# Router logits taken from raw residual rows, with layer norm's mean and deviation put on the 36 logit columns

### What is the reference?

```python
h = layer_norm_2(DEEPNORM_ALPHA * h + mix, ln1_g, ln1_b)
t = h.reshape(b * l, d)
group_probs = softmax(t @ router_group_w + router_group_b)            # 4 groups
g_idx = argmax(group_probs); g_prob = max(group_probs)
exp_logits = einsum("td,gde->tge", t, router_expert_w) + router_expert_b   # 4 x 8 experts
sel_logits = take_along_axis(exp_logits, g_idx)
top_logit, top_idx = top_k(sel_logits, 2)
top_w = softmax(top_logit) * g_prob
...
y = y + (silu(t @ w_gate) * (t @ w_up) * combine) @ w_down             # 32 experts
h = layer_norm_2(DEEPNORM_ALPHA * h + y, ln2_g, ln2_b)
```

### Which lines change?

Router products are made on rows that are transposed before they are normalised. The norm's gain and bias are folded into the router weights by GpSimd (`rw_gain`, 36 columns with gain, 36 with bias), their column sums are made by one product with ones, and VectorE puts mean and deviation on the 36 columns of logits (`router_logits`). Tile 1's normalising and affine rows, formerly one operation and two, are two fused operations, the second of which stands inside the choice of experts. GpSimd's affine on tile 0 now waits for the normalised row. The branch for crowded experts makes its own `hT`. A number of semaphores are merged elsewhere, with the same order of waits.

```diff
 def out_proj:   (TensorE, w_out2)
                         if t == 1 and half == 1:
-                            transposes(norm, 0, 1)
+                            turn_raw(0, 0, 4, 0)
+                            turn_raw(0, 4, KD, 1)
+                            pe.wait_ge(S.rt_w, 1)
+                            mm(psum[:, 3, 0:72], C("ones"), rw_sum, start=True, stop=True).then_inc(S.lg_mm, 1)
...
+            def turn_raw(t, k0, k1, bank):
+                pe.wait_ge(S.raw_x, 2 * t + k0 // 4 + 1)
+                for k in range(k0, k1):
+                    last = nc.tensor.transpose(psum[:, bank, (k - k0) * P:(k - k0 + 1) * P], X[:, t, k * P:(k + 1) * P],
+                                               C("ident"))
+                last.then_inc(S.xn_tr, 1)
...
 def pe_experts:   (TensorE)
-            pe.wait_ge(S.in_rt, 32)
-            pe.wait_ge(S.hT0, 3)
-            for t in range(T):
-                if t == 1:
-                    transposes(5, 1)
-                    keep_warm(4, 1)
-                    pe.wait_ge(S.hT, 6)
-                for k in range(KD):
-                    last = mm(psum[:, 5, 36 * t:36 * t + 36], hT[:, k, tok(t)], Rw[:, k, :],
+            def router(t, k0, k1):
+                for k in range(k0, k1):
+                    last = mm(psum[:, 5 - t, 0:36], hT[:, k, tok(t)], rw_gain[:, k, 0:36],
                               start=(k == 0), stop=(k == KD - 1))
-            last.then_inc(S.lg_mm, 1)
-            keep_warm(6, 3)
+                return last
+            turn_raw(1, 0, 4, 2)
+            pe.wait_ge(S.raw_ev, 2)
+            router(0, 0, 4)
+            turn_raw(1, 4, 6, 3)
+            turn_raw(1, 6, KD, 0)
+            router(0, 4, KD).then_inc(S.lg_mm, 1)
+            pe.wait_ge(S.raw_ev, 3)
+            router(1, 0, 4)
+            pe.wait_ge(S.raw_ev, 4)
+            router(1, 4, 6)
+            pe.wait_ge(S.raw_ev, 5)
+            router(1, 6, KD).then_inc(S.lg_mm, 1)
+            keep_warm(6, 5)
...
 def act_second:   (ScalarE)
-            for t in range(T):
-                ln_sqrt(5, t)
-                act.wait_ge(S.xn_tr, tr_count(4, t))
-                for k in range(4 * t, KD):
-                    last = sc.activation(hT[:, k, tok(t)], psum[:, 2 * t + k // 4, (k % 4) * P:(k % 4 + 1) * P],
-                                         ACT.Identity, bias=V("b3", k, k + 1), scale=V("g3", k, k + 1))
-                last.then_inc(S.hT if t else S.hT0, 1)
+            def raw_out(n, t, k0, k1, bank):
+                act.wait_ge(S.xn_tr, 6 + n)
+                sc.copy(hT[:, k0:k1, tok(t)], psum[:, bank, 0:(k1 - k0) * P].rearrange("p (k n) -> p k n", n=P))\
+                    .then_inc(S.raw_ev, 1)
+            ln_sqrt(5, 0)
+            raw_out(1, 0, 0, 4, 0)
+            raw_out(2, 0, 4, KD, 1)
+            raw_out(3, 1, 0, 4, 2)
+            raw_out(4, 1, 4, 6, 3)
+            raw_out(5, 1, 6, KD, 0)
+            ln_sqrt(5, 1)
...
 def dve_second:   (VectorE)
-            for t in range(T):
-                residual(t, None, proj_wait("w_out2", 10))
-                normalise(5, t)
-            to_hT(4, V("g3"), V("b3"))
+            def raw_half(t, half):
+                y_wait(t, half)
+                half_residual(t, half, b_(4 + 2 * t + half)).then_inc(S.raw_x, 1)
+                dve.wait_ge(S.raw_x, 2 * t + half + 1)
+                return v.bn_stats(stat[:, t, half, :], X[:, t, half * 512:(half + 1) * 512])
+            def raw_moments(t):
+                v.bn_aggr(mv[:, t, :], stat[:, t, :, :].rearrange("p n s -> p (n s)")).then_inc(S.ln_v, 1)
+            def router_logits(t):
+                dve.wait_ge(S.lg_mm, t + 2)
+                dve.wait_ge(S.ln_v, ln_count(5, t))
+                link(v.scalar_tensor_tensor(centred, rt_rows[:, 0:36], mv[:, t, 0:1], psum[:, 5 - t, 0:36],
+                                            ALU.mult, ALU.add))
+                v.scalar_tensor_tensor(every[:, NG * t:NG * t + NG, :].rearrange("p g e -> p (g e)"), centred[:, NG:36],
+                                       rstd[:, t:t + 1], rt_rows[:, 36 + NG:72], ALU.mult, ALU.add)
+                return v.scalar_tensor_tensor(lg[:, t, :], centred[:, 0:NG], rstd[:, t:t + 1], rt_rows[:, 36:36 + NG],
+                                              ALU.mult, ALU.add)
+            y_wait = proj_wait("w_out2", 10)
+            raw_half(0, 0)
+            link(raw_half(0, 1))
+            raw_moments(0)
+            last = raw_half(1, 0)
+            dve.wait_ge(S.ln_s, ln_count(5, 0))
+            link(v.reciprocal(rstd[:, 0:1], sd[:, 0:1]))
+            dve.wait_ge(S.xn_tr, 8)
+            v.tensor_scalar(X[:, 0, :], X[:, 0, :], mv[:, 0, 0:1], rstd[:, 0:1], ALU.subtract, ALU.mult)\
+                .then_inc(S.xn, 1)
+            dve.wait_ge(S.in_rt, 32)
+            dve.wait_ge(S.lg_mm, 1)
+            v.tensor_scalar(rt_rows[:, 0:36], psum[:, 3, 0:36], -1.0, None, ALU.mult)
+            link(v.tensor_tensor(rt_rows[:, 36:72], psum[:, 3, 36:72], rb, ALU.add))
+            link(raw_half(1, 1))
+            raw_moments(1)
+            link(router_logits(0))
+            dve.wait_ge(S.ln_s, ln_count(5, 1))
+            link(v.reciprocal(rstd[:, 1:2], sd[:, 1:2]))
+            dve.wait_ge(S.xn_tr, 11)
             dve.wait_ge(S.in_row0, 48)
-            link(v.tensor_tensor(X[:, 1, :], X[:, 1, :], rowB[:, 0, 0, :], ALU.mult))
-            v.tensor_tensor(X[:, 1, :], X[:, 1, :], rowB[:, 0, 1, :], ALU.add).then_inc(S.afv, 1)
+            v.scalar_tensor_tensor(X[:, 1, :], X[:, 1, :], mv[:, 1, 0:1], rowB[:, 0, 0, :], ALU.subtract, ALU.mult).then_inc(S.xn, 1)
+            link(router_logits(1))
             dve_experts(dve, v, link, chain, residual, normalise)
...
 def dve_experts:   (VectorE)
-            dve.wait_ge(S.lg_mm, 1)
-            dve.wait_ge(S.in_rt, 32)
-            logits = psum[:, 5, 0:72].rearrange("p (t n) -> p t n", t=T)
-            v.tensor_tensor(lg, logits[:, :, 0:NG], rb[:, 0:NG].unsqueeze(1).broadcast_to([P, T, NG]), ALU.add)
-            link(v.tensor_tensor(every.rearrange("p (t g) e -> p t (g e)", t=T), logits[:, :, NG:36],
-                                 rb[:, NG:36].unsqueeze(1).broadcast_to([P, T, NE]), ALU.add))
...
             v.tensor_reduce(dl, m2.rearrange("p (t g) o -> p t (g o)", t=T), AX, ALU.add).then_inc(S.rt_x, 1)
-            dve.wait_ge(S.lg_mm, 2)
+            v.scalar_tensor_tensor(X[:, 1, :], X[:, 1, :], rstd[:, 1:2], rowB[:, 0, 1, :], ALU.mult, ALU.add)\
+                .then_inc(S.afv, 1)
+            dve.wait_ge(S.lg_mm, 4)
...
 def pool_tail:   (GpSimd)
+            pool.wait_ge(S.in_rt, 32)
+            for n, name in enumerate(("g3", "b3")):
+                last = nc.gpsimd.tensor_tensor(rw_gain[:, :, 36 * n:36 * n + 36], Rw,
+                                               V(name).unsqueeze(2).broadcast_to([P, KD, 36]), ALU.mult)
+            link(last)
+            link(nc.gpsimd.tensor_tensor(rw_part, rw_gain[:, 0:4, :], rw_gain[:, 4:KD, :], ALU.add))
+            link(nc.gpsimd.tensor_tensor(rw_part[:, 0:2, :], rw_part[:, 0:2, :], rw_part[:, 2:4, :], ALU.add))
+            nc.gpsimd.tensor_tensor(rw_sum, rw_part[:, 0, :], rw_part[:, 1, :], ALU.add).then_inc(S.rt_w, 1)
             pool.wait_ge(S.in_row0, 48)
-            pool.wait_ge(S.xn_tr, tr_count(4, 0))
+            pool.wait_ge(S.xn, xn_count(5, 0))
...
 SyncE, ahead of the first load that needs perm:
                     sp.wait_ge(S.perm, 1)
                     sp.wait_ge(S.affine, 4)
+                    sp.wait_ge(S.afv, 1)
```

More of the change, by code:

```diff
@@ L196, in build @@
             in_pos in_mla hT0 silu_c xn xn_tr affine hT mod1 mod2 pj_mm pj_ev_a pj_ev_v
[L197 to L200, removed]
+            qn_tr uq_mm rot_tr knope kn_ev sc sm ex nm
+            p_tr p_ev pv_mm mix_ev rqk_tr rqkT rs_mm sT ret rg_mm uq_ev cb_mm ro_mm
+            rg_s gated gt_mm gtB ff_mm ff_rl ff_sq ff_st y2_mm out_done dve act pool
+            ln_s ln_v in_meta meta_v meta_s meta_n hk in_dn g2_mm g2_ev conv cvs
             ba_mm ba_ev sq nsq nr nrmd side_ev br_mm mg mgd z1 zc afv zl zk zm za zw zo zov lg_mm cmb
@@ L203, in build @@
             gram ab rd_mm rd_v rd_a u_mm uv landed8 s_mm sv vn_mm vn_v o_mm o_v os orv on on_tr
-            mod_ev flag sel xg xgv sct yv yh idx hrow xr0 landed9 perm entries
+            mod_ev flag sel xg xgv sct yv yh idx hrow xr0 landed9 perm entries raw_x raw_ev rt_w att_a att_v
             """.split()
@@ L488, in act_side, with pe_second @@
             ins.then_inc(S.side_ev, 1)
-        def pe_second(pe, mm, transposes, out_proj, keep_warm):
+        def pe_second(pe, mm, transposes, turn_raw, out_proj, keep_warm):
             tr = nc.tensor.transpose
@@ L828, in pe_second @@
                 branch(1, m, psum[:, ZB[m // 2], m % 2 * NT:(m % 2 + 1) * NT], osT)
-            out_proj("w_out2", mrg, 5, S.mgd)
-            pe_experts(pe, mm, transposes, keep_warm)
+            out_proj("w_out2", mrg, S.mgd)
+            pe_experts(pe, mm, turn_raw, keep_warm)
```

(120 more changed lines are left out.)

### What does the profiler show before the change?

The page is one execution under the profiler, slowest core; times in us unless marked ns, Lnnn a source line. Parts: engine busy times, 40 slices in busy tenths (PEclk is TensorE's granted clock), DMA queues, the critical chain, the costliest instruction groups (busy, mean ns, idle before and its releaser), DMA issues.

```text
span 915.8 us, 11949 instructions
## 1 busy us (share of the span) xinstructions
PE 876.0 (96%) x4900; PEld 543.7 (59%) x4900; DVE 360.9 (39%) x834; ACT 176.7 (19%) x364; POOL 90.9 (10%) x90
## 2 busy tenths in 40 slices
PE   6999899999999999999999999999999999999984
PEld 3446756766667764688878878577455333333331
DVE  5646816433223338464276311662255111101014
ACT  4126612100000000421341211350021111101001
POOL 0045303301011110300000000000020000000000
PEclk9999999999999999999999999999999999999999
DMA  9998857543334446034253123102988999999993
GB/s 371 430 420 307 325 233 299 207 183 150 129 129 161 193 193 240 1 103 172 92 200 151 31 82 111 74 8 92 379 355 299 371 403 425 418 423 422 420 414 121
DMA packets 24669, 218.40 MB, mean 238 GB/s; under 512 B 3657, under 2 KB 3937, under 8 KB 10018
## 3 DMA queue, kind: packets, MB, share of 16 engines
q1 hardware_dynamic: 21330, 205.76, 56.4%
q0 software_dynamic: 3280, 11.82, 3.5%
HBM read 218.75 MB, written 2.10 MB: 241 GB/s over the span
## 4 chain that ended last, share of the span: by engine, by line
PE 79%; DVE 7%; DMA 6%; SPq 3%; ACT 2%; issue 2%; DVEq 0%; POOLq 0%; ACTq 0%
PE psum L2402 12%; PE psum L2424 9%; PE psum L524 8%; PE psum L477 6%; PE psum L1428 6%; PE psum L2190 4%; DMA scr<-in_gates 4%; PE psum L2383 3%; PE psum L2162 3%; PE psum L786 3%; PE psum L1483 3%; PE psum L1452 3%; DMA ring<-in_stream 2%; PE psum L2134 2%; PE psum L604 2%
## 5 line engine op out<-in xcount | busy, mean ns | idle before, releaser
L2402 PE MATMUL psum<-hT,ring 128*128 128x256 f32 x512 | 115.4, 379 | 1.1 <-issue 1.1
L2402 PEld LDWEIGHTS psum<-hT,ring 128*128 128x128 f32 x512 | 97.1, 190 | 26.7 <-issue 14.2
L524 PE MATMUL psum<-hT,ring 128*128 128x272 f32 (+2 forms) x320 | 72.7, 388 | 0.0
L524 PEld LDWEIGHTS psum<-hT,ring 128*128 128x128 f32 x320 | 60.6, 190 | 11.3 <-issue 0.4
L477 PE MATMUL psum<-hT,ring 128*128 128x256 f32 x256 | 59.8, 391 | 0.0
L2424 PE MATMUL psum<-scr 128*128 128x512 f32 x128 | 59.5, 592 | 0.0
L2863 DVE TENSOR_TENSOR scr<-ring 128x512 f32<-128x512 f32 x16 | 11.1, 692 | 121.6 <-PE psum L2424 121.6
L1428 PE MATMUL psum<-ring,hT 128*32 128x512 f32 (+1 forms) x240 | 56.7, 594 | 2.1 <-DMA scr<-in_gates 2.0
L2190 PE MATMUL psum<-ring,hT 128*128 128x512 f32 (+1 forms) x128 | 53.1, 574 | 2.2 <-ACT hT L2495 2.1
L477 PEld LDWEIGHTS psum<-hT,ring 128*128 128x128 f32 x256 | 48.9, 194 | 7.3 <-issue 0.2
L1428 PE MATMUL psum<-scr,hT 128*64 128x512 f32 (+1 forms) x192 | 51.8, 615 | 1.1 <-issue 1.1
(11 more groups left out here) (562 smaller groups left out, 1252.1 us busy)
## 6 DMA issues: line engine op xcount, KB each, us to landing
ring<-in_stream SPq DMA_DIRECT2D x54, 2048.0 KB, 10.2
ring<-in_gates SPq DMA_DIRECT2D x9, 2048.0 KB, 22.7
ring<-in_downs SPq DMA_DIRECT2D x14, 1024.0 KB, 21.1
scr<-in_gates SPq DMA_DIRECT2D x6, 2048.0 KB, 26.0
scr<-in_gates SPq DMA_DIRECT2D x8, 1024.0 KB, 25.1
scr<-in_downs SPq DMA_DIRECT2D x8, 1024.0 KB, 15.9
scr<-in_stream SPq DMA_DIRECT2D x3, 2048.0 KB, 18.9
rowB<-in_rows POOLq DMA_DIRECT2D x5, 1024.0 KB, 12.2
```

The costliest lines, as they stand in the source:

```text
L524: last = mm(psum[:, g % 4, cols], w[:, k, m * P:(m + 1) * P], hT[:, k, cols], start=(k == 0), stop=(k == KD - 1))
L2402: last = mm(psum[:, f if f < 4 else 0, 0:NT], w[:, k, m * P:(m + 1) * P], hT[:, k, META:L2], start=(k == 0), stop=(k == KD - 1))
```

### What were the times without the change?

| what | us |
|---|---|
| time, median of 3 runs (lowest to highest) | 919.72 (918.04 to 920.28) |
| the profiled execution's own time | 917.63 |
| its span | 915.8 |
| TensorE busy | 876.0 (96%) |
| VectorE busy | 360.9 (39%) |
| ScalarE busy | 176.7 (19%) |
| GpSimd busy | 90.9 (10%) |
| DMA, mean rate | 238 GB/s |

### Faster or slower?

Run time stayed within half a per cent, down by 0.43%.

The changed kernel takes 914.66 us (median of 7, 913.42 to 916.06), the kernel before 918.36 us in the same runs (median of 7, 917.51 to 920.28): ratio 0.9957, 95% interval 0.9945 to 0.9970, or 3.7 us less. The profiled execution's own time is 913.50 us, its span 911.7 us.

The account below looks back on a forecast made before the run. After the choice of experts weight transfers were taken to bound the kernel, idle until `perm`; the choice 4.4 us earlier, less 0.2 us charged, puts `perm` and the end 4.2 us earlier: 915.5 us, range 914.0 to 918.0 us.

Parts of the forecast that it names:

- the idle gap of the weight transfers: Transfer queues before `perm` is written: idle gap shrinks from almost 5 us to about 1 us, end moves by the same amount.
- which VectorE operations leave the way: VectorE, tile 1's last residual to the choice: normalising, feature scaling and second affine operation leave, about 1.2 us each.
- the second fused operation: VectorE, inside the choice: 1.2 us, mostly within the wait for the counting products, charged 0.2 us.
- tile 0's logits: VectorE, ahead of the choice: tile 0's three small logit operations with their wait take 0.8 us.
- tile 1's products: TensorE: tile 1's transposes, evictions and router products run beside the statistics and should be done by then.
- the forecast's terms: VectorE, last residual to the choice: what stays is together 4.8 us of 9.25, so the choice starts about 4.4 us earlier.
- a product of TensorE ahead of it: TensorE, ahead of the last projection: a small product for the 72 columns costs 0.3 us.
- The rival: Second group's gather waits for tile 1's row, some 5 us later in DRAM; whole stream starts later, 922.5 us; slower: chance 0.08.

### Why the time came out at 914.66 us where 915.5 us was forecast

**The cause.** VectorE decides which experts each token takes, and TensorE can't start on the experts before that. The change cuts VectorE's way from tile 1's last residual to the first step of that choice from 9.25 to 5.28 us, so TensorE's first expert products start at 689.08 instead of 693.11 us, and everything behind them takes the same time as before (222.6 and 222.7 us). With TensorE alone held back by 8.0 us of filler (products on constants), and the first weight load behind the choice issued on time, the kernel took 922.53 us, 7.9 us more: the end follows that start one to one.

**The number owes something to luck.** The forecast took 4.2 us off 919.72 us, the median of three; beside the changed kernel the kernel before took 918.36 us, and the gain is 3.7 us. A base 1.4 us too high and a gain 0.5 us too large cancel in part. That the gain came so close although its mechanism was wrong is luck as well, as the next step shows.

**Wrong step: that the idle gap of the weight transfers is what the gain comes out of.** The forecast reasoned that the transfers are saturated behind the choice and idle just before it, so whoever ends the gap earlier ends the kernel earlier. The gap did shrink, and the gain was of its size, but only because the same choice of VectorE starts both the transfers and TensorE. With the first load after the choice alone held back, by some 3.7 us relative to TensorE, the kernel took 915.02 us, 0.4 us more. So 3.7 us of idle transfers were nearly free: all ten expert slots but one were full by then, and some 20 us later the queue waited for TensorE to free slots anyway (busy share 0.80 there, 0.92 with the load held back), so that about half of the lost time was made up. The rest left the stream some 1.9 us behind, but in the trace the last gate transfer landed only 0.5 us later, counted from TensorE's first expert products; why the rest cost nothing stays open. A queue that is 98% busy from 707 to 800 us was not the limit there: in the changed kernel's trace, from 700 to 806 us, SyncE, which issues the loads, waited 49.6 us for slots that TensorE frees, while TensorE, from its first expert products to 806 us, waited for no weights that the trace shows. Only behind that does the chain of waits run over the loads (from 821.65 us, with the last gate transfer from 855.73 us).

**Right: which VectorE operations leave the way, and that the second fused operation costs nothing much.** Normalising, scaling and the second affine operation left it. The second fused operation (1.28 us) stands in the wait for the products that count the tokens of each expert: from the choice to the load order it takes 9.12 us in both kernels, where 0.2 us had been charged.

**Mis-sized: tile 0's logits, 0.8 us with their wait forecast, 1.5 us measured.** 0.81 us of it is VectorE waiting for TensorE's products of tile 0. In TensorE's order their second half stands behind the transposes of tile 1's second half, which wait for tile 1's residual. That it is the order is read from the trace and was not tried on its own. Of tile 1's products the forecast said that they would be done by the time they are needed, and they were (end at 674.16 us, taken at 674.52). So VectorE's way became 3.97 us shorter, not 4.75 us, which is what the forecast's terms give without the 0.3 us for a product of TensorE ahead of it. That product, for the column sums, took the 0.30 us that it had been given (the span from tile 0's transposes to the last residual is 8.24 us against 7.94).

**What was left out: 0.3 and 0.7 us.** The products that gather the first group's rows start 0.05 us after VectorE begins to write the load order; before, they started 0.24 us ahead of it. The trace names no cause for these 0.3 us; with tile 1's rows made by three operations and longer filler the start was 0.24 us ahead again (687.26 against 687.50 us). The 0.7 us is no part of the change here: the profiled execution after is 0.66 us ahead already where tile 0's transposes begin, and other traces of the same code up to there reach that point up to 2.6 us later than it does. So 3.4 us of the 4.03 us between the two traces belong to the change, which the measured 3.7 us (2.8 to 5.1 by the interval) allows.

**What each part is worth.** On VectorE's way to the choice the fused pair that makes tile 1's rows saves 2.04 of the 3.97 us, by the trace of the kernel with these rows made again by three operations; the logits from rows that are not yet normalised save the other 1.93 us. In time the split is less sure. With the three operations back, and the filler lengthened so that TensorE's clock stayed up in the trace, the kernel took 916.21 us, 1.5 us more (0.9 us if each kernel is set against the kernel before timed beside it), and the intervals of the two ratios, 0.9960 to 0.9986 and 0.9945 to 0.9970, overlap. The remaining 2.2 us hold everything else in the change. The pair saves by place: of 3.26 us of three operations (0.81, 1.23, 1.22) one fused operation of 1.29 us is left ahead of the choice, the other hides in a wait. The Trainium skill, VectorE: DVE Perf Modes, section "The perf-mode tier table", says that fp32 `tensor_scalar` runs at twice the rate of fp32 `tensor_tensor`; the trace agrees in kind, by a factor of 1.5, with 0.81 us against 1.22 us for the same 1,024 columns, so fusing the cheap one into a multiplication removes less than one of three equal passes.

**The filler belongs to the gain.** The change also puts five filler products where three were. With three again, and all else as changed, the kernel took 916.02 us, 1.4 us more (0.7 us if each is set against the kernel before timed beside it; the intervals overlap here too, so the size is unsure). In its trace TensorE stood still 2.36 us, its granted clock fell to 0.5 (1.2 GHz), and the products that gather the first group's rows took 5.74 instead of 3.81 us. The mean granted clock of its eight executions is 0.987 to 0.992, that of the changed kernel's seven 0.990 to 0.996. The forecast had named TensorE's filler nowhere. The Trainium skill, TensorE: Matmul & The Clock Gate, section "What's actually happening", says that an idle TensorE falls back to the lower of its two clocks; the trace agrees in the kernel with VectorE's choice held back by 3.6 us (0.50 in three stretches of 4 us after a stand of 4.25 us).

**The rival** of the forecast, that the second group's gather waits for tile 1's later row in DRAM, did not happen: TensorE goes from the first group's products (689.08 + 7.09 us) to the second group's gathered rows at 696.10 us without a wait. With the first load after the choice held back it did wait there, 1.69 us.

**Open.** Whether TensorE's clock gave a part of the 3.7 us is answered only in part. In the profiled execution of the kernel before it fell (0.50 from 680 to 682 us) and was back up ahead of the products that gather the first group's rows; of the other executions only the mean granted clock is on record. It goes with the time: eleven executions of the kernel before at 0.995 have a median of 917.47 us, eleven at 0.987 to 0.989 one of 919.66 us. At like clocks the gain stays: the changed kernel took 913.50 us at 0.995 and 913.42 us at 0.996, and 915.02 us at 0.990 and 916.06 us at 0.991, where fifteen executions of the kernel before at these two clocks have a median of 918.93 us, so 2.9 to 4.1 us less. That the merged semaphores cost or gain nothing was not tried alone. The changed kernel with VectorE held back by 3.6 us and nine filler products has them all and came out at a ratio of 1.0002, which speaks for nothing large; as the clock fell in its trace, that is no close bound.

### What carries over to other kernels?

A gap in a transfer queue can be nearly free where the queue later waits for its consumers, as it did here; hold back the transfers alone, and then the consumer alone, before believing in either, since one event often starts both. When work is taken off the engine that decides, look at what the engine that waits does with its clock, and size its filler anew. And when an engine's order holds a ready product behind one that still waits, a path that was shortened elsewhere can show it as a new wait.

### What did the runs show that was not expected?

A wait of TensorE can cost more than itself. A VectorE delay of 3.6 us ahead of the choice cost 5.8 us in the median, and three operations that put 2.0 us back cost 5.2 us. In both traces products after the wait ran at half the granted clock: 6.19 and 5.89 us instead of 3.81 us for those that gather the first group's rows, 3.78 instead of 1.99 us for four filler instructions. How long TensorE stood still doesn't tell by itself: after 0.64 us the clock stayed at 1.00 in the changed kernel, after 0.82 us it fell with VectorE held back by 3.6 us and nine filler products, after 0.97 us it stayed up with the three operations and seven filler products. The spread shows it too: the single times of the three operations without longer filler run from 914.18 us (mean granted clock 0.994) to 921.30 us (0.987), those of the changed kernel from 913.42 to 916.06 us.
